# A fourth weight slot in the opening stages, transfers and norm work put in another order

### Which function is being tuned?

```python
# second block, layer 0, context side (256 context tokens, model width 1024, float32)
modc = silu(c_ctx) @ ada_w[0] + ada_b[0]              # 1024 x 6144
csh1, csc1, cg1, csh2, csc2, cg2 = jnp.split(modc, 6, axis=-1)
hc = modulate(rms_norm_2(xc, norm1_gain[0]), csh1, csc1)
qc, kc, vc = project_qkv(hc, w_qkv[0], q_gain, k_gain, None)   # 1024 x 1536
oc = context_attention(qc, kc, vc, None)
xc = xc + cg1 * (oc @ w_o[0])                         # 1024 x 1024
h2c = modulate(rms_norm_2(xc, norm2_gain[0]), csh2, csc2)
# then peer_ffn(h2c, ...): scores by peer_w_q, top 16 of the keys, gathered rows

def rms_norm_2(x, gain):
    y = x * lax.rsqrt(jnp.mean(x * x, axis=-1, keepdims=True) + RMS_EPS)
    return y * gain
```

### What was edited?

The ring gets a fourth slot for the groups ahead of the first block, in memory that is otherwise unused then. In `modulation` both sets of squares follow ScalarE's first copy, the sums of squares stand behind the first two products instead of the second and third, and the sine and both roots come one group later on ScalarE. In `project_context` the late constants, and in `context_attention` the keys and values, are issued ahead of the weights. `out_projection` begins ScalarE's work with a square root of one column, which loads that function's table there.

```diff
 WSLOTS = 3
+EARLY_SLOT = WSLOTS
+EARLY_WSLOTS = WSLOTS + 1
...
-            j = min((j for j in range(WSLOTS) if j != LENT_SLOT or g not in kept_free), key=lambda j: last[j])
+            among = range(EARLY_WSLOTS if g < FIRST_AT else WSLOTS)
+            j = min((j for j in among if j != LENT_SLOT or g not in kept_free), key=lambda j: last[j])
...
     def slot(self, g):
+        if self.slot_of[g] == EARLY_SLOT:
+            return self.mem.low[:, 0:KT * 512]
         return self.mem.w[:, self.slot_of[g], :]
...
# out_projection
-            ring.load_to(sp, group + NG_O + WSLOTS, group, lambda n: (s.prod_done, 4 * (n + 1)))
+            ring.load_to(sp, group + NG_O + (WSLOTS if group >= FIRST_AT else EARLY_WSLOTS), group,
+                         lambda n: (s.prod_done, 4 * (n + 1)))
...
         def _(act):
+            sqrt_table(act, m, m.root[:, 0:1])
             for k in range(KT):
                 act.wait_ge(s.added, k + 1)
                 square(act, dst, b.sq, k, s.squared)
...
# modulation
-            ring.load_to(sp, g0 + NG + WSLOTS, g0, lambda n: (s.prod_done, n + 1))
+            ring.load_to(sp, g0 + NG + EARLY_WSLOTS, g0, lambda n: (s.prod_done, n + 1))
...
                 act.activation(b.row[:, g % 2, :], m.ps[:, g % 2, :], ACT.Copy).then_inc(s.copied, 1)
-                if g in SQUARES_AFTER:
-                    squares(SQUARES_AFTER.index(g))
                 if g == 0:
+                    squares(0)
+                    squares(1)
+                if g == 1:
                     act.wait_ge(s.reduced, 1)
                     act.activation(m.rope[:, :, :, :].rearrange("p a b t -> p (a b t)"),
                                    b.angle[:, :, :, :].rearrange("p a b t -> p (a b t)"), ACT.Sin).then_inc(s.sin_done, 1)
-                if g - 1 in SQUARES_AFTER:
-                    root(SQUARES_AFTER.index(g - 1))
+                if g >= 2:
+                    root(g - 2)
...
                     ins.then_inc(s.prod_done, 1)
-                    if g - 1 in SQUARES_AFTER:
-                        n = SQUARES_AFTER.index(g - 1)
-                        if n == 0:
+                    if g < 2:
+                        if g == 0:
                             pe.wait_ge(s.consts_in, 16)
-                        square_sums(pe, m, s.squared, n * KT, b.sq[:, n], m.ps[:, 3 + n, 0:SEQ], s.summed)
+                        square_sums(pe, m, s.squared, g * KT, b.sq[:, g], m.ps[:, 3 + g, 0:SEQ], s.summed)
...
# project_context
-            ring.load_to(sp, g0 + NG_QKV + WSLOTS, g0, lambda n: (s.prod_done, 4 * (n + 1)) if n < 2 else (s.v_done, N // P))
             sp.dma_start(m.c[:, LATE_AT:CONSTS.shape[1]], d.consts[:, LATE_AT:CONSTS.shape[1]]).then_inc(s.consts_in, 16)
+            ring.load_to(sp, g0 + NG_QKV + EARLY_WSLOTS, g0, lambda n: (s.prod_done, 4 * (n + 1)) if n < 2 else (s.v_done, N // P))
             sp.wait_ge(s.consts_in, 16)
...
# context_attention
-            ring.load_to(sp, g0 + NG + WSLOTS, g0, lambda n: (s.mod_done, n + 1))
             sp.dma_start(m.kept_k, m.kT[:, :, :]).then_inc(s.kept, 16)
             sp.dma_start(m.kept_v, m.vtok[:, :, :]).then_inc(s.kept, 16)
+            ring.load_to(sp, g0 + NG + EARLY_WSLOTS, g0, lambda n: (s.mod_done, n + 1))
             sp.wait_ge(s.kept, 32)
```

More of the change, by code:

```diff
@@ L206, in __init__ @@
         self.mem, self.images, self.sizes = mem, images, sizes
-        last = [-1] * WSLOTS
+        last = [-1] * EARLY_WSLOTS
         self.slot_of, self.previous = [], []
         for g in range(len(sizes)):
-            j = min((j for j in range(WSLOTS) if j != LENT_SLOT or g not in kept_free), key=lambda j: last[j])
+            among = range(EARLY_WSLOTS if g < FIRST_AT else WSLOTS)
+            j = min((j for j in among if j != LENT_SLOT or g not in kept_free), key=lambda j: last[j])
             self.slot_of.append(j)
@@ L1569, in build @@
         m.w = sb("w_ring", [WSLOTS, WSLOT])
-        m.w_landed = [ctx.enter_context(nc.semaphore(f"w_landed{i}")) for i in range(WSLOTS)]
+        m.w_landed = [ctx.enter_context(nc.semaphore(f"w_landed{i}")) for i in range(EARLY_WSLOTS)]
         m.xT = sb("xT", [KT, SEQ])
@@ L1631, in column_group_products @@
     return ins
-SQUARES_AFTER = (0, 1)
 def modulation(nc, m, d, ring, g0):
```

### What did one profiled run look like?

How to read it: one execution, slowest core, us unless ns; L and a number is a source line. 1 busy time by engine, 2 the same in 40 slices (tenths; PEclk the granted TensorE clock), 3 DMA queues, 4 the chain that set the end, 5 groups by cost and what they waited for, 6 DMA issues and landing times.

```text
span 3053.6 us, 29749 instructions
## 1 busy us (share of the span) xinstructions
PE 2562.1 (84%) x9452; PEld 1620.8 (53%) x9452; DVE 2217.6 (73%) x5464; ACT 639.9 (21%) x1775; POOL 1221.0 (40%) x1028
## 2 busy tenths in 40 slices
PE   7788786899987777999879998888878999977776
PEld 5577664688875556886444444333335444433222
DVE  3328878799878687776778888875644698787665
ACT  3311212200012031001332222222223322211111
POOL 0002543555565345563414454343410344544431
PEclk9889898999997798999989999999999999999999
DMA  6737875899998578997759999999951999999997
GB/s 260 281 117 271 323 280 209 335 360 384 400 343 307 200 257 341 409 409 299 281 201 415 419 420 413 420 420 416 398 224 59 375 413 420 420 420 420 420 420 305
DMA packets 210092, 1029.41 MB, mean 337 GB/s; under 512 B 23472, under 2 KB 25264, under 8 KB 143632
## 3 DMA queue, kind: packets, MB, share of 16 engines
q0 software_dynamic: 147456, 805.37, 66.0%
q1 hardware_dynamic: 61200, 217.61, 19.0%
q10 hardware_dynamic: 1280, 4.54, 0.4%
HBM read 1022.25 MB, written 5.18 MB: 336 GB/s over the span
## 4 chain that ended last, share of the span: by engine, by line
PE 45%; DMA 27%; DVE 19%; issue 3%; POOL 3%; ACT 2%; SPq 1%; DVEq 0%; ACTq 0%; POOLq 0%; another core or an unknown queue 0%
PE ps L1273 10%; PE ps L2724 8%; DMA own<-in_peer_uv,ctx_expert 8%; DMA w_ring<-in_peer_uv,ctx_expert 5%; PE ps L1285 5%; PE ps L2484 4%; DMA w_ring<-in_weights 2%; DMA qT<-in_peer_uv,ctx_expert 2%; PE ps L1189 2%; PE ps L465 2%; PE ps L2156 2%; DMA ctx_ring<-in_peer_uv,ctx_expert 2%; DVE own L3143 2%; DMA low<-in_peer_uv,ctx_expert 2%; DMA xT<-in_peer_uv,ctx_expert 2%
## 5 line engine op out<-in xcount | busy, mean ns | idle before, releaser
L2724 PE MATMUL ps<-own,consts_sb 128*128 128x512 f32 x840 | 403.4, 612 | 60.5 <-ACT consts_sb L2972 60.4
L2447 POOL DMA_INDIRECT own<-in_peer_uv,ctx_expert x210 | 230.7, 1098 | 471.6 <-PE ps L2724 302.5
L1273 PE MATMUL ps<-mix,w_ring 128*128 128x256 f32 x1408 | 308.3, 382 | 15.9 <-DVE mix L406 15.9
L3143 DVE SCALAR_TENSOR_TENSOR own<-own,htok 128x1024 f32<-128x1024 f32 x210 | 255.7, 1222 | 87.6 <-DMA own<-in_peer_uv,ctx_expert 85.7
L1449 POOL DMA_INDIRECT ctx_ring<-in_peer_u,ctx_expert x124 | 158.9, 1282 | 393.5 <-DVEq L2027 237.0
L2724 PEld LDWEIGHTS ps<-own,consts_sb 128*128 128x128 f32 x840 | 157.8, 195 | 274.6 <-issue 171.6
L1273 PEld LDWEIGHTS ps<-mix,w_ring 128*128 128x128 f32 x1408 | 270.1, 192 | 54.2 <-issue 16.8
L1449 POOL DMA_INDIRECT ctx_ring<-in_peer_v,ctx_expert x147 | 189.0, 1286 | 159.4 <-DVE low L1466 129.1
L2724 PE MATMUL ps<-w_ring,consts_sb 128*128 128x512 f32 x384 | 189.5, 626 | 54.7 <-ACT consts_sb L2972 54.5
L2484 PE MATMUL ps<-w_ring,hT 128*128 128x512 f32 (+1 forms) x480 | 227.1, 586 | 9.6 <-ACT hT L416 4.7
L2967 ACT ACTIVATE consts_sb<-consts_sb 128x2 f32<-128x2 f32 x256 | 52.0, 203 | 832.2 <-DVE consts_sb L3126 832.0
(11 more groups left out here) (497 smaller groups left out, 4767.2 us busy)
## 6 DMA issues: line engine op xcount, KB each, us to landing
w_ring<-in_weights SPq DMA_DIRECT2D x392, 512.0 KB, 8.6
own<-in_peer_uv,ctx_expert POOLq DMA_INDIRECT x210, 18.9
ctx_ring<-in_peer_v,ctx_expert POOLq DMA_INDIRECT x147, 10.1
ctx_ring<-in_peer_u,ctx_expert POOLq DMA_INDIRECT x124, 6.6
ctx_more<-in_peer_v,ctx_expert POOLq DMA_INDIRECT x109, 11.3
consts_sb<-in_consts SPq DMA_DIRECT2D x1, 1536.0 KB, 10.3
w_ring<-in_peer_uv,ctx_expert POOLq DMA_INDIRECT x96, 32.4
ctx_ring<-in_peer_uv,ctx_expert POOLq DMA_INDIRECT x82, 20.3
```

The costliest lines, as they stand in the source:

```text
L1273: ins = pe.matmul(m.ps[:, GU[j % 4], part * SEQ:(part + 1) * SEQ], w[:, k, (j % 2) * P:(j % 2 + 1) * P], m.hT[:, k, 0:SEQ], start=(k == 0) ...
L2447: pool.indirect_dma_start(out=entry(e), out_offset=None, in_=table, in_offset=bass.IndirectOffsetOnAxis(ap=m.expert[:, blk, k:k + 1], axis ...
L2724: ins = pe.matmul(taken(blk, half), m.diag[:, e % DIAGS, :], entry(e)[:, D + half * 512:D + (half + 1) * 512], start=(k == 0), stop=(k == ...
L3143: v.scalar_tensor_tensor(out=u, in0=u, scalar=1.0, in1=m.htok[:, :], op0=ALU.mult, op1=ALU.mult, accum_out=m.dots[:, recent(e)]).then_inc( ...
```

### How long did it take before?

| what | value |
|---|---|
| median of three runs | 3047.64 us (3044.74 to 3052.46) |
| the profiled execution | 3055.36 us |
| its span in the profile | 3053.6 us |
| mean granted TensorE clock | 0.938 |
| TensorE matmul busy | 2562.1 us (84%) |
| VectorE busy | 2217.6 us (73%) |
| ScalarE busy | 639.9 us (21%) |
| GpSimd busy | 1221.0 us (40%) |
| moved by DMA | 1029.41 MB, mean 337 GB/s |

### What happened to the run time?

Faster: a run takes 0.81% less time than it did.

| kernel | median, us | lowest to highest, us | ratio to before, 95% interval |
|---|---|---|---|
| before | 3048.15 (4 runs) | 3044.74 to 3052.46 | |
| changed | 3023.90 (4 runs) | 3019.78 to 3026.53 | 0.9919 [0.9901, 0.9936] |

The change takes 24.25 us off the time. The profiled executions differ by more, 3053.6 - 3018.0 = 35.6 us.

The account below looks back on a forecast made before the run. The prediction placed the effect in the first 200 us, where stages follow each other with all engines joined. Gains of 2.5 + 10.3 + 9.5 + 1.3 = 23.6 us took 3047.6 to 3024 us, 8 times in 10 between 3017 and 3032.

Parts of the forecast that it names:

- the two large terms: Projection and attention stages: late constants issued first gain 10.3 us, the write of the values issued first gains 9.5 us.
- The constants: Projection stage: the chain ends in an uncovered 10.30 us constants' transfer; issued first, it lands under the products; gain 10.3 us.
- The values: Attention stage: the values' write ends it; TensorE would start near 149.6 us instead of 159.10; gain 9.5 us.
- The norm order: Modulation stage: one 3.65 us sum of squares leaves TensorE's chain, but the reciprocal comes out last; gain 2.5 us.
- a sum at the lower clock: Modulation stage: the moved sum, if at the lower clock, would push the second product back; gain could be nil.
- a fourth slot only adds transfers: Modulation stage: the extra slot's transfers come behind those that are awaited; no gain or loss counted.
- The table load: Behind the last squares, a 1.28 us load leaves the chain; gain 1.3 us, nothing in the first block's two layers.
- What follows: After the opening stages: same instructions on the same slots, so it should only move forward, 3047.6 to 3024 us.
- the feared way: Later DMA-bound stages: gathers and weight transfers meet in another phase, longer waits, time near 3058 us; chance of slower 0.01.

### Why the prediction held, and which of its steps did not

Forecast were 3024 us and a gain of 23.6; measured were 3023.9 and 24.25. The mechanism of the two large terms was right. That the total fits as closely as it does is luck: three small places came out 4.25 us worse than forecast, and the sum left out an effect of 5.8 us.

**The main cause of the outcome.** Transfers that SyncE used to issue behind all weights of a stage, the late constants in the projection and the keys and values in the attention stage, held up the stage's end. Issued first, they land under the stage's own work. With these two moves alone the kernel took 3029.4 us and, a second time, 3028.0, against 3049.8 and 3048.0 before: 20 of the 24 us. In the first of these traces the first block started at 248.64 us, against 273.98 before and 248.75 with the whole change. With everything but the two moves it took 3049.1, and the first block started at 274.70.

**The constants, forecast 10.3 us.** Right. TensorE's idle time ahead of the attention stage went from 12.57 to 2.27 us.

**The values, forecast 9.5 us.** Right, 10.92 to 1.41 us. The forecast took the stage's end from the engine that was done last (VectorE at 149.10 us) and not from the length of the transfer, 10.22 us; that is the way to size such a step.

**The clock, left out.** Here the sum failed as a sum. I counted only the idle time. Before, TensorE came out of each wait at the lower level: granted clock 0.58 in the first 9.5 us of the attention stage and 0.78 over the first 48 matmuls of the output projection, which took 13.56 us. After, both stretches read 1.00, the 48 matmuls take 10.63 us, and the two stages gain 2.90 and 2.93 us beyond the idle time: 5.8 us, a quarter of the whole. That it was the clock is shown by a run that moved no transfer and only filled the two waits with unused products: the attention stage began at 103.04 us, no earlier than before, yet both heads ran at 1.00, and the stages shortened by 2.85 us (after taking off a write 1.01 us shorter) and 2.93 us. The Trainium skill, in "TensorE: Matmul & The Clock Gate", section "What's actually happening", describes the gate in this way: low is the default, and activity releases it. The trace agrees, with 0.58 after an idle wait and 1.00 after a filled one.

**The norm order, forecast 2.5 us.** Failed. "One sum of 3.65 us leaves TensorE's chain" is true, and the first sum of squares did move into the wait for the second weights, but what it gave was taken back on the way, in two traces of the changed kernel by different things. In the first, that sum took 5.99 us in place of 3.65 and ended at 25.05 us, some 2.6 us after the second weights could be used (the second product began at 22.26 us before, and at 22.45 in the second trace). The forecast had named this case, a sum at the lower clock. The four products and their turns were done some 2 us earlier all the same. Then the two reciprocals, 1.76 us each and back to back until 39.2 us, held the gains, so that the projection started only 0.69 us earlier (41.60 against 42.29), and its first 32 matmuls took 10.12 us instead of 8.78. In the second trace the sum took 3.69 us, and the wait that ended last was another: the weights of the fourth product came at 34.20 us, after TensorE had been idle for 2.55 us. The forecast held that a fourth slot only adds transfers behind those that are awaited; here the transfer into it was itself awaited. The fourth product and its turns then took 6.36 us in place of 3.74, and the projection started at 42.79 us.

Over all traces, the projection started at 42.29 to 43.21 us with the old order (five traces) and at 41.60 to 42.79 with the new one (three), but its first 32 matmuls took 8.75 to 8.83 us with the old and 9.50 to 10.12 with the new. So TensorE's first sum of the squares of a head, which follows them, stood at 51.07 to 52.04 us with the old order and at 51.13 to 52.87 with the new: the new order is worth nothing that can be seen. I had held that it costs 0.65 us; with the old order alone put back the sum stood at 51.93, so that was wrong too.

Why the moved sum was slow can be read from the trace's own list of granted clocks. It begins only at 23.72 us in the first trace, at full clock; the clock column counts the time ahead of it as 1.00. At half rate from 19.06 to 23.72 us and at full rate from there to 25.05 us, TensorE does the work of 2.33 + 1.33 = 3.66 us, the length of this sum elsewhere (3.65). With both moves of transfers put back the list begins at 22.52 us and the sum took 5.38 us, which comes out at 3.66 in the same way; in the second trace of the changed kernel it begins at 18.00 us, ahead of the sum, which took 3.69. So it was the lower level (for the time ahead of the list that is worked out from the lengths, and it fits all three traces) and not ScalarE's squares, which took 2.55 us in the first trace and in the second.

**The table load, forecast 1.3 us.** Mis-sized. In the chain before, the load followed the last squares for 1.28 us, but the last sum of squares ran beside it. With the load gone, that sum is what the root waits for, 0.71 us. Taken from stage lengths, 39.00 - 35.54 = 3.46 us less the clock's 2.93, the early load gave 0.53 us; with the two moves of transfers alone, where the load stays, the stage took 36.06 us, 0.52 more than without it. In the two layers of the first block it showed nothing, as forecast: in the first, VectorE's gathered rows lie between its last addition and the reciprocal, 3.05 us from start to start before and 3.04 after, and in the second a gathered row ends the stage in both traces.

**What follows, forecast to only move forward.** Nearly so by the times: 25.2 us gained by the first block's start, 24.25 us at the end; the feared way, to 3058 us by longer waits of the later stages, did not come. The reason given, "the same instructions on the same slots", is not quite so: by the ring's rule, which takes the slot used longest ago, the first block's first five weight groups lie in slots 1, 2, 0, 1, 2 after four early slots, where they lay in 0, 1, 2, 0, 1. The profiled executions' 35.6 us include 10.4 us behind that start, 10.1 of it in the first block up to its last norm (910.0 against 899.9 us). That stretch took 899.9 to 903.2 us in four traces with the fourth slot, and 908.1 to 910.0 in three of four without it. The fourth, the kernel with filled waits, has the code of before there and took 900.6, so one trace is no measure of the change. Whether the fourth slot, or the other order of slots that comes with it, gives something there stays open: the whole change beat the two moves by 5.5 and 3.7 us in two comparisons of medians (in the first, the kernel before differed by 1.7 us between the two series), the intervals of their ratios overlapping both times, and everything but the two moves gave 0.7 us, with an interval from 6.4 us gained to 0.9 lost.

**The sum.** Constants 10.3, values 9.5, clock 5.8, table 0.5, norm order and projection's head -0.65, queries and their end -0.3: 25.2 us. Against the forecast that is +5.8 for the clock, -3.15 for the norm order, -0.8 for the table and -0.3 for the rest.

### What carries over to other kernels?

Where a stage waits for all its transfers at its end, issue first those whose data is ready at its start; behind weights that wait for slots they begin when the stage's work is over. When sizing a wait that goes away, look past its end: if TensorE stood idle for some 10 us, read the granted clock of the stretch behind it, and count the matmuls there at their length at full clock. When a piece is taken off the chain, first find what will end last in its place, on every engine; here the reciprocals, the fourth group of weights and the last sum took most of what two pieces gave.

### What did the runs show of the hardware?

- Unused work in a wait paid: 11.39 and 9.66 us of products in two idle stretches made the two stages behind them 2.85 and 2.93 us shorter, and the one run timed 3038.83 us against 3044.47 for the fastest of 13 runs without them.
- The idle time just ahead did not by itself set the clock of the projection's first 32 matmuls. After 2.25 us of it they took 8.75 to 8.83 us in five traces (0.81 granted in the kernel before), but 10.07 us (0.71) in one where the fourth product had waited 2.55 us for its weights and it and its turns had run slow; after 3.69 us they took 10.12 (0.70), after 4.30 us 9.50 (0.75).
- The clock column says nothing sure at the very start. The first product (16 matmuls from 14.3 us on) took 3.64 us, the same product later 1.92, and the column reads 1.00 for both, because the trace's list of granted clocks begins only later (18.0 to 26.9 us in the eight traces). There the length of the matmul is the better witness.
- The bare wait was much longer than the data: 0.25 MB of values took 10.22 us to land (at the 381 GB/s of that stage they would be some 0.7 us, an estimate), behind four weight pieces of 0.5 MB issued just ahead. That part of it is queueing was argued from the order of the issues and not isolated.
